# Gate tiles between the steps of a recurrence, group norm in thirds, and modulation dots inside the passes

### What does this kernel compute?

```python
mod = silu(c) @ w_ada + b_ada        # six vectors of 1024: shift, scale, gate of the mixer and of the FFN
h = modulate(rms_norm(x, g_pre_mix), shift_m, scale_m)
p = h @ w_in                         # among others p_ga and p_gb, two gates of 1024 channels each
# y_a: a recurrence over the tokens (12 heads of 64), then a group norm by head
yn = (y - mean) * rsqrt(var + GN_EPS) * lnx_w + lnx_b
y_a = ((yn + bonus) * gate) @ w_a
y_b = dilated_attention_mix(...)     # ends with @ w_b
merged = sigmoid(p_ga) * y_a + sigmoid(p_gb) * y_b
x = x + gate_m * rms_norm(merged @ w_out, g_post_mix)
h = modulate(rms_norm(x, g_pre_ffn), shift_f, scale_f)
u, gt = split(h @ w_ffn_in)          # the first FFN
x = x + gate_f * rms_norm((silu(u) * gt) @ w_ffn_out, g_post_ffn)
```

### What was edited?

32 more gate products are laid into the recurrence by tables: `FILL_FRONT` ahead of a unit, `FILL_UNIT` behind its transposes, `FILL_LEVEL` ahead of a level, `FILL_TAIL`, `FILL_ZT` and `FILL_YC` in the tail. `fill(j, count)` issues the next `count` products of tile j, into bank 7. Tiles 7 to 11 are done so, and four remain behind the recurrence. The bonus product, which had bank 7, goes into free columns of banks 4 and 5. ScalarE copies tiles 8 to 11 out inside the passes. The group norm works on thirds of 512 columns, and ScalarE does its scale and bias. Eleven dots (rows 16 to 26) go into VectorE's passes 1 and 2; their rows are loaded into a slot of `ring` (`mid_tile`), and gate chunk 3 follows into that slot when they are done. Five dots (rows 27 to 31) stand behind merge tiles 8 to 12; SyncE loads row 31 behind the rest of w_out, pos and the gate row. silu(c) lies in `c2_row` all along; c_2 is loaded there after the last dot, and ScalarE squashes it behind its first step of the first FFN. VectorE's wait for it stays where it was. The diff, cut to its core:

```diff
--- before.py
+++ after.py
...
-        c_row = arena[:, 22400:23424]
+        c_row = c2_row[:]
...
-        gate_raw = [row[:, j * S:(j + 1) * S] for j in range(4)] + [cos2[:], sin2[:], raw_all[:, 512:512 + S], scratch[:, 2568:2568 + S]]
+        gate_raw = [row[:, j * S:(j + 1) * S] for j in range(4)] + [cos2[:], sin2[:], raw_all[:, 512:512 + S], scratch[:, 2568:2568 + S],
+                                                             shifted[:, 18 * S:19 * S], shifted[:, 19 * S:20 * S], now[:, 0:S], rot[:, 0]]
...
+        late0, late1 = places(20992, D, D)
+        mid_tile = ring[:, (G_GATES + 1) % 2].rearrange("p (b n) -> p b n", b=4)
...
+        BEFORE, MID = 12, 11
...
-                sp.dma_start(late_tile[r % 4], T["ada"][r // 4, :, (r % 4) * D:(r % 4 + 1) * D]).then_inc(apart_full[r % 4], 16)
+                to = mid_tile[:, r % 4] if r < 16 + MID else late_tile[r % 4]
+                sp.dma_start(to, T["ada"][r // 4, :, (r % 4) * D:(r % 4 + 1) * D]).then_inc(apart_full[r % 4], 16)
...
-                    sp.wait_ge(c_ready, 1)
-                    sp.dma_start(c2_row[:], T["c_2"].broadcast_to([P, D])).then_inc(s_c, 16)
...
+            sp.wait_ge(cm_full, 32 + 8)
+            for r in range(16, 16 + MID):
+                late_row(r)
+            sp.wait_ge(apart_used, 2 * KD + 16 + MID)
+            load(g + 3, T["gates1"][3], (cm_full, 48))
             sp.wait_ge(pass_done, PAIRS // 2)
-            load(g + 3, T["gates1"][3], (cm_full, 48))
-            sp.dma_start(c_late, T["c"].broadcast_to([P, D])).then_inc(s_c, 16)
-            for r in range(16, 20):
-                late_row(r)
-            sp.wait_ge(gn_sums, 2)
-            sp.dma_start(now[:], T["layers"][0]).then_inc(s_layers, 16)
             load(g + 4, T["w_b"], (ym_full, 8))
             sp.dma_start(side, T["w_out"][1]).then_inc(side_loaded, 16)
-            for r in (20, 21):
+            for r in range(16 + MID, 31):
                 late_row(r)
+            sp.wait_ge(cm_evac, CM_G + BEFORE + 1)
+            sp.dma_start(now[:], T["layers"][0]).then_inc(s_layers, 16)
...
                 load(g + 5 + c, T["w_a"][c], (ym_full, 8 + 4 * (c + 1)))
-            for r in range(22, 26):
-                late_row(r)
             load(g + 7, T["w_out"][0], (bank_full, 3))
-            for r in (26, 27):
-                late_row(r)
-            sp.wait_ge(gn_pool, 1)
+            sp.wait_ge(gn_pool, 3)
             sp.dma_start(pos_i, T["pos"].broadcast_to([P, S])).then_inc(s_lora, 16)
-            sp.wait_ge(cm_evac, CM_G + 9)
             row_in(0)
-            for r in range(28, 32):
-                late_row(r)
+            late_row(31)
+            sp.wait_ge(apart_used, ROWS1)
+            sp.dma_start(c2_row[:], T["c_2"].broadcast_to([P, D])).then_inc(s_c, 16)
...
-                tile(TG, CM_G, j, early_gate.w, bank[3 if j in (1, 7) else 0][:, 0:S], terms)
+                tile(TG, CM_G, j, early_gate.w, bank[7 if j >= 7 else 3 if j == 1 else 0][:, 0:S], terms)
+
+            def fill(j, count):
+
+                first = fill.done.get(j, 0)
+                fill.done[j] = first + count
+                early_gate(j, range(first, first + count))
+
+            fill.done = {}
...
+                FILL_FRONT = {(0, 1): (7, 3), (1, 0): (9, 2), (2, 0): (10, 2)}
+                FILL_UNIT = {(0, 1): (7, 2), (0, 2): (7, 3), (0, 3): (8, 2), (1, 1): (9, 3), (2, 1): (10, 2)}
+                FILL_LEVEL = {(0, 2): (9, 1), (0, 3): (9, 1), (1, 2): (10, 1), (1, 3): (10, 1)}
+                FILL_TAIL = {0: (9, 1), 1: (11, 1), 2: (11, 1)}
+                FILL_ZT = {2: (11, 3)}
+                FILL_YC = {0: (10, 2), 1: (11, 2), 2: (11, 1)}
...
-                    if terms:
-                        early_gate(7, terms)
+                    if (ps, n) in FILL_UNIT:
+                        fill(*FILL_UNIT[ps, n])
                     wait(pe, sc_ready, u)
                     if h == 0:
-                        mm(bank[7][:, 0:S], K("blockones"), cs[:, lp], start=True, stop=True)
+                        for e in range(2):
+                            mm(bank[4 + e][:, 5 * C:5 * C + P], K("blockones"), cs[:, lp, e * P:(e + 1) * P], start=True, stop=True)
...
-                                early_gate(7, range(4, KD))
+                                fill(8, 6)
...
+                    fill(*FILL_TAIL[ps])
...
+                    if ps in FILL_ZT:
+                        fill(*FILL_ZT[ps])
...
+                    fill(*FILL_YC[ps])
...
-                for n, terms in enumerate(((), range(2), (), range(2, 4))):
-                    unit(0, n, terms)
+                for n in range(4):
+                    unit(0, n)
...
                 for n in range(3):
-                    last = mm(bank[n], K("blockones"), ymix[:, n * 512:(n + 1) * 512], start=True, stop=True)
-                last.then_inc(gn_sums, 1)
-                w = chunk(G_GATES + 2)
-                tile(TG, CM_G, 8, w)
-                pe.wait_ge(gn_dve, 2)
+                    mm(bank[n], K("blockones"), ymix[:, n * 512:(n + 1) * 512], start=True, stop=True).then_inc(gn_sums, 1)
+                w = chunk(G_GATES + 3)
+                tile(TG, CM_G, 12, w, bank[3][:, 0:S])
+                pe.wait_ge(cm_evac, CM_G + 12)
                 for n in range(3):
-                    last = mm(bank[5 + n], K("blockones"), sq[:, n * 512:(n + 1) * 512], start=True, stop=True)
-                last.then_inc(gn_sums, 1)
-                tile(TG, CM_G, 9, w, bank[3][:, 0:S])
-                pe.wait_ge(gn_dve, 3)
-                for j in range(10, 16):
-                    if j == 12:
-                        w = chunk(G_GATES + 3)
-                    tile(TG, CM_G, j, w)
+                    pe.wait_ge(gn_dve, 2 * n + 2)
+                    mm(bank[5 + n], K("blockones"), sq[:, n * 512:(n + 1) * 512], start=True, stop=True).then_inc(gn_sums, 1)
+                tile(TG, CM_G, 13, w, bank[4][:, 0:S])
+                pe.wait_ge(gn_dve, 9)
+                for j in range(14, 16):
+                    tile(TG, CM_G, j, w, bank[5 if j == 14 else 4][:, 0:S])
...
+                if f == 0:
+                    act.wait_ge(s_c, 32)
+                    F(c2_row[:], c2_row[:], ACT.Silu).then_inc(c_ready, 1)
...
+                        early_gate(10)
+                    if ps == 0:
+                        early_gate(9)
...
-                for j in range(8):
+                act.wait_ge(cm_evac, CM_G + BEFORE)
+                for j in range(BEFORE):
                     f(sig[:, j * S:(j + 1) * S], gate_raw[j], ACT.Sigmoid)
-                channel_major(TG, CM_G, 0, (8,))
-                act.wait_ge(gn_dve, 3)
-                f(sq, sq, ACT.Sqrt).then_inc(root_ready, 1)
+                channel_major(TG, CM_G, 0, (12,))
+                for n in range(3):
+                    c = slice(n * 512, (n + 1) * 512)
+                    act.wait_ge(gn_dve, 7 + n)
+                    f(sq[:, c], sq[:, c], ACT.Sqrt).then_inc(root_ready, 1)
+                channel_major(TG, CM_G, 0, range(13, 16))
+                for w in range(PAIRS):
+                    c = slice(w * S, (w + 1) * S)
+                    act.wait_ge(gn_pool, w // 2 + 1)
+                    f(dev[:, c], dev[:, c], ACT.Identity, bias=PR("lnx_b", w, w + 1), scale=PR("lnx_w", w, w + 1)).then_inc(gn_scaled, 1)
...
-            act.wait_ge(s_c, 32)
-            f(c2_row[:], c2_row[:], ACT.Silu).then_inc(c_ready, 1)
...
-            act.wait_ge(s_c, 48)
-            f(c_late, c_late, ACT.Silu).then_inc(c_ready, 1)
-            channel_major(TG, CM_G, 0, range(9, 16))
...
-                dot(late_tile[r % 4], c_late, mod_raw[:, 0, 4 * FIRST + r:4 * FIRST + r + 1]).then_inc(apart_used, 1)
+                dot(mid_tile[:, r % 4] if r < 16 + MID else late_tile[r % 4], c_row, mod_raw[:, 0, 4 * FIRST + r:4 * FIRST + r + 1]).then_inc(apart_used, 1)
...
-                        v(tt(col(r_t, w), bank[7][:, 0:S], col(v_t, w), ALU.mult))
+                        by_half = lambda a: col(a, w).rearrange("p (t n) -> p t n", t=2)
+                        v(tt(by_half(r_t), psum[:, 4:6, 5 * C:5 * C + P], by_half(v_t), ALU.mult))
...
+                        if j == 0 and ps:
+                            for r in ((16, 17), (18, 19, 20))[ps - 1]:
+                                ada_late(r)
...
+                        if ps == 2 and j:
+                            ada_late(20 + j)
...
+                    if ps == 2:
+                        ada_late(25)
+                        ada_late(26)
...
-                dve.wait_ge(gn_sums, 1)
-                stt(dev, psum[:, 0:3].rearrange("p b n -> p (b n)"), -1.0 / HD, ymix, ALU.mult, ALU.add).then_inc(gn_dve, 1)
-                dve.wait_ge(gn_dve, 1)
-                tt(sq, dev, dev, ALU.mult).then_inc(gn_dve, 1)
-                dve.wait_ge(gn_sums, 2)
-                ts(sq, psum[:, 5:8].rearrange("p b n -> p (b n)"), 1.0 / HD, GN_EPS, ALU.mult, ALU.add).then_inc(gn_dve, 1)
```

(47 more changed lines are left out.)

14 lines of the change are left out of this document (9 added, 5 removed).

### What did one profiled run look like?

One profiled execution on the slowest core, in us unless ns is written; L12 is line 12 of the kernel. 1 busy time (PEld: TensorE's weight loads), 2 busy tenths in 40 slices (PEclk: granted clock), 3 DMA queues, 4 the chain that ended last, 5 costly groups with the idle time before them and its releaser, 6 DMA issues.

```text
span 1622.1 us, 29436 instructions
## 1 busy us (share of the span) xinstructions
PE 1575.8 (97%) x11714; PEld 1365.4 (84%) x11714; DVE 1132.0 (70%) x1803; ACT 734.9 (45%) x1082; POOL 282.1 (17%) x343
## 2 busy tenths in 40 slices
PE   7999988999999999999999999999999999999998
PEld 7997688777888888888996988888888898698887
DVE  7877555666778868787667478785878756755554
ACT  5643433304444453444556443434444445644443
POOL 3222254134100000000025000000000013400000
PEclk9999999999999999999999999999999999999999
DMA  9845200684888757876631587856887662164531
GB/s 392 351 169 207 66 3 3 226 296 179 335 332 300 271 224 298 331 304 237 212 137 36 230 341 293 332 211 247 320 327 300 244 223 80 58 247 160 228 155 65
DMA packets 60261, 363.84 MB, mean 224 GB/s; under 512 B 14080, under 2 KB 14848, under 8 KB 39296
## 3 DMA queue, kind: packets, MB, share of 16 engines
q1 hardware_dynamic: 60160, 362.42, 58.7%
HBM read 361.32 MB, written 1.08 MB: 223 GB/s over the span
## 4 chain that ended last, share of the span: by engine, by line
PE 76%; DVE 12%; issue 5%; ACT 3%; DMA 2%; POOL 1%; SPq 0%; DVEq 0%; POOLq 0%; ACTq 0%
PE psum L932 16%; PE psum L939 9%; PE psum L890 4%; PE psum L953 4%; PE psum L954 4%; PE psum L955 4%; DVE arena L2085 3%; PE psum L1028 3%; DVE split L2136 2%; PE psum L1453 2%; PE psum L1128 2%; PE psum L1399 2%; PE psum L1423 2%; PE psum L1006 1%; PE psum L1424 1%
## 5 line engine op out<-in xcount | busy, mean ns | idle before, releaser
L2109 DVE TENSOR_TENSOR split<-ring,split 128x2048 fp32r<-128x2048 f32 x100 | 229.3, 2297 | 197.0 <-ACT split L1633 194.6
L932 PE MATMUL psum<-split 128*128 128x512 f32 x1440 | 334.4, 389 | 1.1 <-DVE scratch L2125 1.1
L1633 ACT ACTIVATE split<-ring 128x2048 fp32r<-128x2048 f32 x100 | 190.2, 1907 | 298.4 <-PE psum L939 266.0
L932 PEld LDWEIGHTS psum<-split 128*128 128x128 f32 x1440 | 269.8, 188 | 57.3 <-issue 1.5
L2786 POOL TENSOR_TENSOR scratch<-scratch 128x512 f32<-128x512 f32 x45 | 58.5, 1299 | 773.9 <-ACT scratch L1658 773.9
L939 PEld LDWEIGHTS psum<-split 128*128 128x128 f32 x1440 | 178.7, 192 | 3.5
L939 PE MATMUL psum<-split 128*128 128x256 f32 x1440 | 179.8, 283 | 0.0
L2085 DVE CUSTOM_DVE_ANT_0 arena<-arena,c_row 128x1024 f32<-128x1024 f32 x144 | 167.6, 1219 | 0.0
L953 PE MATMUL psum<-split 128*128 128x512 f32 x400 | 156.3, 391 | 0.0
L954 PE MATMUL psum<-split 128*128 128x512 f32 x400 | 156.2, 391 | 0.0
L955 PE MATMUL psum<-split 128*128 128x512 f32 x400 | 155.6, 389 | 0.0
(11 more groups left out here) (475 smaller groups left out, 3124.3 us busy)
## 6 DMA issues: line engine op xcount, KB each, us to landing
ring<-in_up SPq DMA_DIRECT2D x55, 2048.0 KB, 10.4
arena<-in_ada SPq DMA_DIRECT2D x168, 512.0 KB, 6.5
ring_down<-in_down SPq DMA_DIRECT2D x55, 1024.0 KB, 4.9
ring<-in_in SPq DMA_DIRECT2D x15, 2048.0 KB, 8.7
arena<-in_ada_head SPq DMA_DIRECT2D x8, 1024.0 KB, 16.1
ring<-in_in_k SPq DMA_DIRECT2D x8, 1024.0 KB, 16.2
ring<-in_gates SPq DMA_DIRECT2D x4, 2048.0 KB, 8.7
ring_down<-in_w_out SPq DMA_DIRECT2D x3, 2048.0 KB, 12.9
```

Of the source, the lines that this page charges most:

```text
L932: mm(bank[4 + j], up_hi[:, h, a], h_both[:, kt_].rearrange("p s n -> p (s n)"), start=(kt_ == 0), stop=(kt_ == KD - 1), skip_group_check=True)
L1633: F(up_hi[:, h], ring[:, (g + c) % 2, h * 2048:(h + 1) * 2048], ACT.Copy).then_inc(up_high, 1)
L2109: tt(up_lo[:, h], ring[:, (g + c) % 2, h * 2048:(h + 1) * 2048], up_hi[:, h].bitcast(F32), ALU.subtract).then_inc(up_low, 1)
```

### What were the times without the change?

| | |
|---|---|
| time, median of 3 | 1622.61 us |
| profiled execution | 1623.93 us; span 1622.1 us, granted clock 0.998 |
| PE busy | 1575.8 us, 97% of the span |
| PEld, DVE, ACT, POOL busy | 1365.4 us (84%), 1132.0 (70%), 734.9 (45%), 282.1 (17%) |
| chain that ended last, by engine | PE 76%, DVE 12%, issue 5%, ACT 3%, DMA 2% |
| DMA | 363.84 MB, mean 224 GB/s |

### What happened to the run time?

Change in run time: +0.81%.

The changed kernel takes 1637.2 us (median of 4 runs, 1636.96 to 1639.92) against 1623.4 for the kernel before: ratio 1.0081, 95% interval 1.0061 to 1.0101. It is slower, and above the forecast's own range of 1626 to 1635. Its profiled execution has a span of 1635.6 us against 1622.1, 13.5 us more. Within one kernel the time goes with the mean granted clock: of 57 further runs of the kernel before, 19 at 0.999 have spans of 1618.0 to 1619.9 us, six at 0.995 of 1623.1 to 1627.6.

What follows compares the result with a forecast made beforehand. TensorE was taken to bound the kernel, with VectorE's group norm nearly equal after the recurrence. +1.2 - 1.5 + 2.0 - 10.4 + 6.6 + 7.5 + 3.0 = +8.4 us gave 1631.0; own range 1626 to 1635, wide range 1620 to 1638.

Steps and rivals of the forecast that it cites:

- Merge start, -10.4: After the recurrence: VectorE's merge starts 25.9 us behind the first sum instead of 36.4, 10.4 us less.
- Rival (d): Group norm: contention with GpSimd and the columns' waits leave 5 us of the 10.4 saved; 1636.4 us, chance 0.10.
- Row 31, +6.6: Merge: row 31 lands late behind w_out, pos and gate row, VectorE's reads queue, TensorE's last tile waits; +6.6 us.
- Rival (a): Merge: not slower, since row 31 is in time with queued DMAs served side by side; 1623.4 us, chance 0.14.
- c_2, +7.5: First FFN: VectorE's unchanged wait for c_2's late Silu holds up its subtractions and product, so TensorE idles; +7.5 us.
- Rival (b): Merge and first FFN: faster, neither stall comes; 1614.9 us, or 1612.9 with the dots at nothing; chance 0.06.
- The clock, +3.0: After three new TensorE stalls: half-clock spells cost 1.0 us each, +3.0 in all; bounds 0 and 4.5.
- Rival (c): Clock: each stall costs a whole spell (4.5 instead of 3.0) and fills don't remove the old one; 1634.0 us, chance 0.20.
- The recurrence, +1.7: Recurrence: fills +1.2, clock in pass 0 -1.5 and moved dots +2.0; its length to stay within 3 us of 101.
- the term of -1.5: Recurrence, pass 0: with the pauses filled the clock should stay full; -1.5 us, at worst 0.
- 2.0 forecast: Recurrence passes: eleven moved dots and GpSimd's work can exclude each other; +2.0 us, bounds 0 and 4.
- 1.2 with a bound of 3: Recurrence: 32 fill products, 13.8 us, against 12.7 us of TensorE pauses; +1.2 us, bounds 0.5 and 3.

Runs made afterwards that it cites:

- the kernel before with eight banks: Kernel before the change, only its merge tiles going through eight PSUM banks instead of two; 1621.5 us, ratio 1.0003.
- the thin fills: Changed kernel with eight merge banks, row 31 early, c_2's wait and dots moved, here without 18 of 24 fill products of tiles 9 to 11; 1608.75 us.
- the dots moved: Changed kernel with eight merge banks, row 31 early and c_2's wait moved, plus dots taken from the heads of passes 1 and 2; 1612.2 us.
- the kernel with row 31 early: Changed kernel with the load of modulation row 31 issued ahead of w_out's chunk instead of behind w_out, pos and gate row; 1630.2 us.
- short dots: Changed kernel with the eleven dots in the passes (rows 16 to 26) covering 8 of their 1024 elements; 1637.1 us.
- the three-edit kernel: Changed kernel with eight merge banks, row 31 loaded ahead of w_out, and VectorE's wait for c_2 moved to its dots; 1614.1 us, ratio 0.9945.

### Why the prediction came out as it did

The direction and the mechanisms were right, and 1637.2 us lies just inside the wide range of 1620 to 1638. Two terms of the sum, the clock and the recurrence, were too small, by 4.7 and 2.5 us. The other terms together were too large by 2.2.

- **Merge start, -10.4:** -10.6, at 25.8 us behind the first sum where 25.9 was worked out. Rival (d) is out: the thirds alone are worth 5.9 us of it. The reciprocals beside GpSimd's thirds keep their pace, 9.77 us for three against 9.75 for one:

```profile
306.26 9.77 DVE L2504 RECIPROCAL arena<-arena 128x512 f32<-128x512 f32 x3
...
309.69 1.27 POOL L2958 TENSOR_TENSOR arena<-arena 128x512 f32<-128x512 f32 x1 [29.31 <-DVE arena L2504]
```

The Trainium skill (SBUF — State Buffer, "Who interferes with whom") says that a VectorE instruction with two inputs in SBUF contends with GpSimd's reads, and one with at most one input, outside the two-port modes, does not. Both halves agree here: the dots of 1.22 us took up to 1.74 beside GpSimd, GpSimd's 0.72 became 1.70, and the reciprocals lost nothing.

```profile
271.87 1.74 DVE L2118 CUSTOM_DVE_ANT_0 ring<-ring,c_row 128x1024 f32<-128x1024 f32 x1
```

- **Row 31, +6.6:** 5.9 us of gap. The queue landed in the order of issue: w_out at 348.99 us, pos at 350.66, the gate row at 352.03, row 31 at 353.26, its own 10.3 us behind its issue. Rival (a) is out.
- **c_2, +7.5:** 7.0 us of gap. Rival (b) is out.
- **The clock, +3.0:** the term that failed. "Part of it passes before work resumes, so I take 1.0 for each stall". The stages' growths less the gaps (the first gap lies ahead of its stage) give 2.9, 2.35 and 2.45 us, 7.7 in all, above the bound of 4.5. That bound took a spell as the 1.5 us of pass 0, where the spell was 3.4 us long; behind these gaps they were 6.8 us, and most of one lay on resumed work. Rival (c) had the right cause and the same too-small size for it. The price is not fixed either: in three other runs the same first gap of 3.97 us was followed by a spell of 3.4 us and cost 1.4 to 1.7.
- **The recurrence, +1.7:** +4.2, also mis-sized, and beyond its "within 3 us". The half-clock spell of pass 0 is gone, as forecast: in the view of the earlier trace rows its 32 products took 1.89 us. But that the fills did it is not shown: the kernel before with eight banks has the old pauses and no spell there. So the term of -1.5 holds for this pair of profiles, in part by luck of the profiled execution. The dots cost 2.3 (2.0 forecast), though at pass 1's head and, in this profile, not at pass 2's. The fills are the mis-sized term: 2.6 us for the 18 products of tiles 9 to 11 that the thin fills leave out, 0.9 of it in pass 0's levels, and at most 3.7 us for all fills (87.1 less 83.4, with the dots moved but still in the passes), instead of 1.2 with a bound of 3. The prediction let nearly every group stick out of its pause by under 0.1 us.
- **What the prediction didn't see:** TensorE's idle stretch ahead of merge tile 2 is named in it ("having done the two merge tiles for which it has banks, idles") and priced by its clock alone. It is not inherent in the column chain: with eight banks it is gone, and row 31's wait ceases to matter, 13.6 us in all.

Sum by the traces: +4.2 - 10.6 + 5.9 + 7.0 + 7.7 - 0.8 = +13.4, where the prediction had +8.4.

### What carries over to other kernels?

When an edit makes one engine's path shorter, ask what kept the other engine from running ahead before: here two PSUM banks were enough while TensorE was the bound, and eight took off 13.6 us once it was not. A wait belongs directly ahead of the instruction that needs it, and a load goes ahead of larger ones that are wanted later; one wait and one load moved in this way turned the change from 0.8% slower to 0.2% faster. Price a stall on TensorE as the gap and the products that then run at half clock: here 2.4 to 2.9 us on top of gaps of 4 to 7 us, and 1.4 to 3.0 over all runs with such gaps.

### What did the runs show of the hardware that was not expected?

The spells at half clock last 3.4, 6.8 or 10.2 us in the records, and the same gap does not always bring the same one: the c_2 gap of 7.04 us has one of 6.8 us in the changed kernel and 10.2 us in the kernel with row 31 early, and the stage takes 20.7 and 21.1 us. Between 30 us and the end of TensorE's work every spell in the thirteen profiles has an idle stretch of TensorE ahead of it, even where TensorE is busy throughout the spell itself, as from 278.7 to 285.5 us with short dots. All 14 gaps of 3.9 to 7.0 us are followed by a spell. Of shorter ones some are and some are not: one gap of 1.55 us, in the second blocks, stands in all thirteen profiles and is followed by a spell in four, and the pauses of pass 0 in the kernel before (0.8, 0.9 and 0.4 us) in one profile of two. What decides between them stays open.

```profile
588.32 1.91 PE L890 MATMUL psum<-hT,ring 128*128 128x128 f32 x15 [1.55 <-DVE hT L2237]
...
562.99 3.33 PE L890 MATMUL psum<-hT,ring 128*128 128x128 f32 x14 [1.55 <-DVE hT L2239]
```

The first line is the changed kernel, at full clock; the second the three-edit kernel, with a spell from 563.0 to 566.4 us. The recurrence itself came out in steps of about 1 us between kernels with the same code for it (first sum 88.9 to 90.8 us behind the first level update in eight of them), so a microsecond there tells nothing from one profile.
